# A decoder layer on one core: norms in place at its seams, a wider conditioning product, reordered first scores and eight output buffers

## The chip, the cores and the metric

The kernel runs on one NeuronCore of a Trainium2 chip. The metric is the device time of one execution in microseconds (us). Engines are called as in the profile: PE (TensorE, matmuls; PEld is its weight load), DVE (VectorE), ACT (ScalarE), POOL (GpSimd) and SP (SyncE, which here issues the DMA transfers). Each engine works through its own list of instructions in order, and they wait for each other by semaphores.

## The reference

One layer with D = 1024, for a prompt of 1024 tokens and 8 samples of one token, 1032 columns in all. Feed-forward width 2816. Cut to what matters:

```python
mod = (jax.nn.silu(c) @ w_ada + b_ada).reshape(c.shape[0], 9, 1, D_MODEL)   # conditioning
h = x * (1 + mod[:, 1]) + mod[:, 0]
x = layer_norm(ALPHA * x + 0.5 * mod[:, 2] * swiglu(h, ffn1_wg, ffn1_wu, ffn1_wd), ln_g[0], ln_b[0])
h = x * (1 + mod[:, 4]) + mod[:, 3]
out = mixer(h)               # dilated attention (8 heads), windowed GQA with sinks (8 heads)
x = layer_norm(ALPHA * x + mod[:, 5] * out, ln_g[1], ln_b[1])
h = x * (1 + mod[:, 7]) + mod[:, 6]
x = layer_norm(ALPHA * x + 0.5 * mod[:, 8] * swiglu(h, ffn2_wg, ffn2_wu, ffn2_wd), ln_g[2], ln_b[2])
```

`c` has nine rows (one for the prompt, eight for the samples), `w_ada` is 1024 x 9216. Everything is float32, the outputs too: the last x, transposed back to tokens, and the new keys and values.

## The kernel before, in words

Activations lie transposed: a partition is a feature, a column a token. The 1032 columns make three groups of 344 (`TG`, `NG`); the last group ends with the eight samples. A float32 product is three matmuls on parts rounded high and low, `Whi*Hhi + Whi*Hlo + Wlo*Hhi` (`mm3`, L209 to L213). ACT makes the high parts of weights and inputs, POOL the low parts of weights (L313), DVE the low parts of inputs.

A feed-forward network runs over 11 chunks. A chunk has six units (two column tiles of the hidden width by three groups): 48 matmuls for gate and up, `Hhi` and `Hlo` times weights, then SiLU on ACT (L393), the product GF on DVE (L427), its high part on ACT (L399) and low part on POOL (L472). Then come 24 "downs" of six matmuls, which DVE adds to the residual Y (L434). Gate and up of a unit use one of two pairs of PSUM banks, so unit i + 2 waits for GF of unit i. A chunk's six weight pieces come through a ring of three buffers RAW, fetched by SP in the order s = 0 to 5 (L305); ACT splits pieces 0 and 1 of the next chunk right behind unit 2 of this one (L309), ahead of the SiLU of unit 3. The chunks of FFN1 are chunk 0, a loop of three turns over two chunks each (chunks 1 to 6), and 7 to 10 written out; FFN2 has a loop of one chunk.

Conditioning. The first 2048 columns come before FFN1 (L502). The rest is done inside FFN1, in groups: `ada_fetch` (SP) brings each 512-column tile of `w_ada` in two halves of 1 MB into buffers ADA, `ada_pe` (L541) multiplies a half, tile i on the PE columns 32i to 32i + 31, all into bank 7, and `ada_dve`, `ada_turn_pe` and `ada_turn_dve` bring the sum out, transpose it and add the bias. A second half's fetch waits for the first half's product, since the buffers are the same. ADA lies over NT, scratch of the layer norms' inputs.

Seams. At each of `ln[1]` (FFN1 to projection), `ln[2]` (mixer to FFN2) and `ln[3]` (FFN2 to output) the engines hand a group around: PE sums for the mean, DVE centers Y (L654), ACT squares (L732), PE sums for the variance (L639), ACT takes the root (L736, after a table load), DVE inverts it (L671), multiplies Y by gain and 1/std into NT (L690), ACT adds the shift and rounds (`Hhi`, L750), DVE forms `Hlo` (L703). The normalized Y of the residual is made apart: DVE multiplies (L720), ACT adds (L727). For the first input (`init`) there is no norm: NT on DVE (L685), then Hlo (L706).

Attention starts with the samples' new keys (`samp_new_dve`: L1472 to L1482, the last of it a fill of PZ, which waits for the stores of keys and values), then units of scores (PE L968, DVE L1002 with a running maximum U_NEG). The samples' own chain ends with their values (PE L1418).

The output transposes Y on PE (L2000) block by block of 128 tokens, ACT copies one half of a block (L1567), DVE the other (L1570), and SP stores it from one of four buffers (L1663).

Of the kernel before, what the change touches and what calls it, by code (L numbers as in the profile page):

```python
# [9 lines left out]
P = 128  # L10
# [104 lines left out]
def build(nc, io):  # L115

    ctx = ExitStack()
    with ctx:
# [60 lines left out]
        for i in range(3):  # L179
            ADA.append(arena.at(f"ADA{i}", [P, KT // 2, 512], F32, o)); o += 2 * KT * 512  # L180
# [39 lines left out]
        ada_in = [sem(f"ada_in{i}") for i in range(3)]  # L220
# [51 lines left out]
        ln_samp, ln_samp_hi, ln_scaled_y = (sem(x) for x in ("ln_samp", "ln_samp_hi", "ln_scaled_y"))  # L272
# [128 lines left out]
        def refill_after(units, i):  # L401

            last = max(n for n, (j, g) in enumerate(units) if j == 0)
            return range(0, 2) if i == last else range(2, 6) if i == len(units) - 1 else ()

        def ffn_act(act, x, r, ub, db, units, more, before=UNIT_D, done=0, norm=None, proj=False):

            for i, (j, g) in enumerate(units):
# [12 lines left out]
                if norm is not None and 1 <= i < 4:  # L421
                    norm_y_act(act, norm, i - 1)
# [17 lines left out]
        def ffn_dve(dve, x, r, ub, db, units, ada=(), before=None, norm=None, down0=0, done=0):  # L440

            for i in range(done, len(units)):
                if before is not None and (not done and i < NG):
                    norm_y(dve, before, i)
                gf_dve(dve, x, ub + i, i)
                if before is not None and done and i <= NG:
# [4 lines left out]
            if len(ada) == 2:  # L451
                ada_turn_dve(dve, *ada[-1][:2])
                dve.wait_ge(ada_evac, 2 * ada[-1][0] + 7)
                prep_gate(dve, 2, 0.5)
            for g in range(len(units) // 2):
# [4 lines left out]
                for d in range(KT):  # L460
                    v = KT * g + d
                    if norm is not None and v == 2 * KT + 4:
                        center(dve, norm, 1)
# [3 lines left out]
                    if d == 2 and g == 0 and turns and len(ada) == 1:  # L467
# [1555 lines left out]
```

## Time and profile before

| what | value |
|---|---|
| median of 3 runs | 2281.07 us (2275.48 to 2281.56) |
| profiled execution | 2280.34 us, its span 2278.5 us |
| PE busy | 2171.7 us, 95% of the span |
| DVE, ACT, POOL busy | 800.7, 568.0, 624.1 us |
| granted PE clock, mean | 0.982 |
| moved by DMA | 171.36 MB |

The profile covers one execution. Busy shares are averages over stages of different kind. The timeline gives for each instruction or run of instructions its start, its duration, the tiles and, in brackets, how long the engine stood before it and what released it. PEclk is the granted clock as a part of 2.4 GHz; 0.5 is the lower level, 1.2 GHz.

### The profile page before, as it was taken

Reading aid. Unit: us, or ns where it says so; the run is one execution under the profiler, and the core shown is the slowest. Engines: PE = TensorE matmul, PEld = TensorE weight load, DVE = VectorE, ACT = ScalarE, POOL = GpSimd, SP = SyncE. Lnnn points to the kernel's source line nnn. Section 1 sums busy time; section 2 is a strip of 40 time slices with the busy share of each in tenths; the row PEclk is TensorE's granted clock in tenths of the full one; section 3 lists DMA queues with packets and bytes.
Section 4 is the critical chain, followed back from the end, with each engine's and each line's share of the span. In section 5 each row is a group of like instructions: output and inputs, shape, how many; then the busy total and the mean of one; then the engine's idle time right before and its main releaser. Section 6 shows DMA issues by size and latency. Waiting matters only on the chain.

```text
span 2278.5 us, 33154 instructions
## 1 busy us (share of the span) xinstructions
PE 2171.7 (95%) x13244; PEld 1990.6 (87%) x13244; DVE 800.7 (35%) x1763; ACT 568.0 (25%) x1072; POOL 624.1 (27%) x397
## 2 busy tenths in 40 slices
PE   6999999999999999999789889989999999999996
PEld 2899999999999997998644459889999999999995
DVE  1432212321123339102455652762222212222228
ACT  2211121111111114322355550351111121111114
POOL 1422232223232230133233342132323232323210
PEclk8999999999999999999989999999999999999999
DMA  8463213222121020422442012111111111111001
GB/s 287 158 203 111 93 38 111 93 93 88 61 95 54 28 56 1 157 62 88 143 140 84 1 38 65 38 38 56 45 48 50 42 47 45 54 38 55 28 1 75
DMA packets 167775, 171.36 MB, mean 75 GB/s; under 512 B 14235, under 2 KB 130699, under 8 KB 167157
## 3 DMA queue, kind: packets, MB, share of 16 engines
q1 hardware_dynamic: 167668, 169.84, 23.0%
q8 instruction: 80, 1.31, 0.2%
q14 instruction: 27, 0.21, 0.0%
HBM read 156.91 MB, written 19.20 MB: 77 GB/s over the span
## 4 chain that ended last, share of the span: by engine, by line
PE 87%; DVE 7%; SPq 2%; ACT 2%; issue 1%; DMA 1%; POOL 0%; DVEq 0%; ACTq 0%
PE psum L211 26%; PE psum L213 25%; PE psum L212 25%; PE psum L1075 2%; PE psum L541 2%; PE psum L1134 1%; PE psum L976 1%; PE psum L639 1%; PE psum L1431 1%; SPq L494 1%; DVE NT L690 1%; DVE Hlo L703 1%; DVE RSTD L671 1%; PE psum L968 1%; DVE Y L654 1%
## 5 line engine op out<-in xcount | busy, mean ns | idle before, releaser
L211 PE MATMUL psum<-Hhi,Whi 128*128 128x344 f32 x2736 | 882.9, 323 | 26.7 <-DVE GF L427 9.9
L213 PE MATMUL psum<-Hhi,Wlo 128*128 128x344 f32 x2736 | 878.8, 321 | 0.0
L212 PE MATMUL psum<-Hlo,Whi 128*128 128x344 f32 x2736 | 878.2, 321 | 0.0
L313 POOL TENSOR_TENSOR Wlo<-RAW,Whi 128x1024 fp32r<-128x1024 f32 x158 | 393.1, 2507 | 690.4 <-ACT Whi L309 689.7
L211 PEld LDWEIGHTS psum<-Hhi,Whi 128*128 128x128 f32 x2736 | 519.2, 190 | 37.4 <-issue 22.5
L213 PEld LDWEIGHTS psum<-Hhi,Wlo 128*128 128x128 f32 x2736 | 518.9, 190 | 0.0
L212 PEld LDWEIGHTS psum<-Hlo,Whi 128*128 128x128 f32 x2736 | 518.2, 189 | 0.3
L427 DVE TENSOR_TENSOR GF<-SIL,psum 128x344 f32<-128x344 f32 x132 | 67.7, 513 | 898.3 <-ACT SIL L393 898.2
L434 DVE SCALAR_TENSOR_TENSOR Y<-psum,G,Y 128x344 f32<-128x344 f32 (+1 forms) x528 | 300.9, 572 | 181.4 <-PE psum L213 181.4
L211 PE MATMUL psum<-Ghi,Whi 128*128 128x344 f32 x1056 | 341.4, 323 | 9.8 <-DVE Y L434 5.3
L212 PE MATMUL psum<-Glo,Whi 128*128 128x344 f32 x1056 | 338.8, 321 | 0.0
L213 PE MATMUL psum<-Ghi,Wlo 128*128 128x344 f32 x1056 | 338.1, 320 | 0.0
L472 POOL TENSOR_TENSOR Glo<-GF,Ghi 128x344 fp32r<-128x344 f32 x132 | 125.8, 953 | 725.1 <-ACT Ghi L399 725.1
L309 ACT ACTIVATE Whi<-RAW 128x1024 fp32r<-128x1024 f32 x158 | 159.5, 1048 | 521.0 <-PE psum L213 461.2
L393 ACT ACTIVATE SIL<-psum 128x344 f32<-128x344 f32 x132 | 60.3, 457 | 692.0 <-PE psum L213 692.0
L211 PEld LDWEIGHTS psum<-Ghi,Whi 128*128 128x128 f32 x1056 | 198.5, 188 | 19.5 <-issue 7.5
L213 PEld LDWEIGHTS psum<-Ghi,Wlo 128*128 128x128 f32 x1056 | 199.5, 189 | 0.0
L212 PEld LDWEIGHTS psum<-Glo,Whi 128*128 128x128 f32 x1056 | 199.0, 188 | 0.4
L1075 PEld LDWEIGHTS psum<-ident,SLOT 128*128 128x128 f32 x408 | 47.8, 151 | 55.0 <-POOL SLOT L1063 29.8
L399 ACT ACTIVATE Ghi<-GF 128x344 fp32r<-128x344 f32 x132 | 65.0, 492 | 87.2 <-DVE GF L427 86.3
L1075 PE MATMUL psum<-ident,SLOT 128*128 128x128 f32 x408 | 66.7, 302 | 18.4 <-POOL SLOT L1063 10.3
L1063 POOL TENSOR_SCALAR SLOT<-SLOT,U_RDEN 128x128 f32<-128x128 f32 (+7 forms) x64 | 47.0, 748 | 82.7 <-DVE U_RDEN L1048 82.7
(196 smaller groups left out, 1309.3 us busy)
## 6 DMA issues: line engine op xcount, KB each, us to landing
ADA<-in_w_ada SPq DMA_DIRECT2D x38, 1024.0 KB, 9.2
RAW<-in_ffn_wg SPq DMA_DIRECT2D x44, 512.0 KB, 3.9
RAW<-in_ffn_wu SPq DMA_DIRECT2D x44, 512.0 KB, 3.7
RAW<-in_ffn_wd SPq DMA_DIRECT2D x44, 512.0 KB, 3.7
RAW<-in_w_in SPq DMA_DIRECT2D x36, 256.0 KB, 3.4
SK<-in_cache_a_k SPq DMA_DIRECT2D x24, 256.0 KB, 3.4
SK<-in_cache_a_v SPq DMA_DIRECT2D x24, 256.0 KB, 3.8
joint_rows<-joint_heads SPq DMA_DIRECT2D x1, 4608.0 KB, 28.0
```

Source lines behind the costliest of these rows:

```text
L211: pe.matmul(out, whi, xhi, start=first, stop=False)
L212: pe.matmul(out, whi, xlo, start=False, stop=False)
L213: return pe.matmul(out, wlo, xhi, start=False, stop=last)
L309: act.activation(Whi[slot][:, :, :], RAW[raw][:, :, :], ACT.Copy).then_inc(W[phase].hi, 1)
L313: pool.tensor_tensor(Wlo[slot][:, :, :], RAW[raw][:, :, :], Whi[slot][:, :, :].bitcast(F32), ALU.subtract).then_inc(W[phase].ready, 1)
L393: act.activation(SIL[i % 2][:, :], bank[2 * (i % 2)][:, 0:TG], ACT.Silu).then_inc(x.silu_done, 1)
L399: act.activation(Ghi[j][:, group(g)], GF[i % 2][:, :], ACT.Copy).then_inc(x.g_hi, 1)
L427: dve.tensor_tensor(GF[i % 2][:, :], SIL[i % 2][:, :], bank[2 * (i % 2) + 1][:, 0:TG], ALU.mult).then_inc(x.gf_done, 1)
L434: last = dve.scalar_tensor_tensor(Y[:, d, cols], bk[:, 0:n], G9[:, d, 0:1], Y[:, d, cols], ALU.mult, ALU.add)
L472: pool.tensor_tensor(Glo[j][:, group(g)], GF[i % 2][:, :], Ghi[j][:, group(g)].bitcast(F32), ALU.subtract).then_inc(x.g_ready, 1)
L1063: pool.tensor_scalar(s, s, U_RDEN[:, u % 3, e:e + 1], 1.0, ALU.mult, ALU.mult).then_inc(normed, 1)
L1075: last = pe.transpose(bank[4 + p % 2][:, j * P:(j + 1) * P], slot(u, e)[:, c:c + P], ident[:, :])
```

## The change

1. Conditioning products have four column tiles in place of three: four groups in place of five, both halves of a group in the same chunk, in chunks 0 to 3 (first half ahead of unit 3, second after unit 5). There are four ADA buffers, and `modrow` and its transposes have 128 rows. The two-chunk loop of FFN1 becomes a loop over chunks 1 to 3 with conditioning and one over 4 to 9 without.
2. Seams. Y is multiplied by 1/std in place, in two halves (`scaled`); `input_dve` then makes NT and Hlo in turns, one k after the other; ACT rounds `Hhi` straight from Y with gain and shift. The residual's Y is wholly ACT's in `ln[2]` and `ln[1]`. The square root's table is loaded early (`load_sqrt`), the second group's center moves behind the downs, the first unit takes gate and up in turns over k, and the SiLU and GF of unit 1 are done before the loop over units (in chunk 0 of both networks). In FFN2's first chunk the refill of s = 0 and 1 goes to the end.
3. Attention. `samp_new_dve` stands behind the first scores, the fill of PZ in `samp_prob_dve`, one part of the samples' transposes a unit later.
4. Output. Eight buffers, half-blocks of 256 KB stored one by one; blocks 5 to 8 (the last is the samples) are transposed k by k behind the last group's norm; the root of group 2 stands ahead of the second group's normalization on ACT.

```diff
-        for i in range(3):
+        for i in range(4):
             ADA.append(arena.at(f"ADA{i}", [P, KT // 2, 512], F32, o)); o += 2 * KT * 512
...
-            for i in range(3):
-                sp.wait_ge(ada_done, 3 * q + i + 1)
+            for i in range(4):
+                sp.wait_ge(ada_done, 4 * q + i + 1)
                 sp.dma_start(ADA[i][:, :, :], wada[:, 4 * half:4 * half + 4, bass.ds((base + i) * 512, 512)]
                              ).then_inc(ada_in[i], 16)
...
             for k in range(4):
-                for i in range(3):
+                for i in range(4):
                     ins = pe.matmul(bank[MISC][32 * i:32 * i + 32, :], siluT[:, 4 * half + k, :], ADA[i][:, k, :],
...
+        def scaled_at(n, g, half):
+            return 2 * (NG * n.i + g) + half + 1
+
         def scaled(dve, n, g):
...
+            for half in range(2):
+                y = Y[:, 4 * half:4 * half + 4, group(g)]
+                dve.tensor_tensor(y, y, RSTD[g][:, :].unsqueeze(1).to_broadcast([P, KT // 2, TG]),
+                                  ALU.mult).then_inc(ln_scaled, 1)
+
+        def input_dve(dve, n, g):
...
+            for k in range(KT + 1):
+                if k < KT:
+                    step = dve.tensor_scalar(NT[g % 2][:, k, 0:cols], Y[:, k, own], A9[:, k, 0:1], B9[:, k, 0:1],
                                              ALU.mult, ALU.add)
...
+                if k:
+                    dve.wait_ge(ln_hi, n.k_at(g, k - 1))
+                    dve.wait_ge(ln_input, n.k_at(g, k - 1))
+                    dve.tensor_tensor(Hlo[:, k - 1, own], NT[g % 2][:, k - 1, 0:cols],
+                                      Hhi[:, k - 1, own].bitcast(F32), ALU.subtract).then_inc(ln_lo, 1)
...
+        def norm_y_act(act, n, g):
+            act.wait_ge(ln_lo, n.k_at(g, KT - 1))
             for k in range(KT):
                 y = Y[:, k, group(g)]
-                last = act.activation(y, y, ACT.Identity, bias=yv[:, 1, k:k + 1])
+                last = act.activation(y, y, ACT.Identity, bias=yv[:, 1, k:k + 1], scale=yv[:, 0, k:k + 1])
...
+        def load_sqrt(act):
+
+            act.activation(epst[:, 1:2], epst[:, 0:1], ACT.Sqrt)
...
-            ffn_fetch_chunk(sp, ffn[1], 2)
-            ada_fetch(sp, 7, 3, 1)
-            with sp.Fori(2, 4) as g:
-                ffn_fetch_chunk(sp, ffn[1], 2 * g - 1)
-                ada_fetch(sp, 3 * g + 4, 2 * g, 0)
-                ffn_fetch_chunk(sp, ffn[1], 2 * g)
-                ada_fetch(sp, 3 * g + 4, 2 * g + 1, 1)
-            for half in range(2):
-                ffn_fetch_chunk(sp, ffn[1], 7 + half)
-                ada_fetch(sp, 15, 8 + half, half)
-            with sp.Fori(9, CH) as c:
+            ada_fetch(sp, 8, 3, 1)
+            with sp.Fori(2, 4) as c:
+                ffn_fetch_chunk(sp, ffn[1], c)
+                ada_fetch(sp, 3 * c + 5, 2 * c, 0)
+                ada_fetch(sp, 3 * c + 5, 2 * c + 1, 1)
+            with sp.Fori(4, CH) as c:
                 ffn_fetch_chunk(sp, ffn[1], c)
...
-            with pe.Fori(1, 4) as g:
-                ffn_pe(pe, ffn[1], 2 * g - 1, 6 * (2 * g - 1), UNIT_D * (2 * g - 1), FULL, ((g, 3 * g + 4, 0),))
-                ffn_pe(pe, ffn[1], 2 * g, 6 * (2 * g), UNIT_D * (2 * g), FULL, ((g, 3 * g + 4, 1),))
-            for c in (7, 8):
-                ffn_pe(pe, ffn[1], c, 6 * c, UNIT_D * c, FULL, ((4, 15, c - 7),))
-            ffn_pe(pe, ffn[1], 9, 54, 9 * UNIT_D, FULL)
+            with pe.Fori(1, 4) as c:
+                ffn_pe(pe, ffn[1], c, 6 * c, UNIT_D * c, FULL, ((c, 3 * c + 5, 0), (c, 3 * c + 5, 1)))
+            with pe.Fori(4, CH - 1) as c:
+                ffn_pe(pe, ffn[1], c, 6 * c, UNIT_D * c, FULL)
...
             square(act, ln[3], 2)
             out_half(act, 0, 1)
             out_half(act, 1, 1)
+            std(act, ln[3], 2)
             input_hi(act, ln[3], 1)
-            std(act, ln[3], 2)
-            out_half(act, 2, 1)
+            for b in range(2, 5):
+                out_half(act, b, 1)
             input_hi(act, ln[3], 2)
```

SP's queue from the end of chunk 1's fetches into those of chunk 2, before (L305 weights RAW, L531 conditioning weights ADA; `ada_done` counts products of conditioning tiles):

```order
L305 DMA RAW_57<-in_ffn_wd 128x1024 [waits ffn1_w_ready]
L305 DMA RAW_58<-in_ffn_wd 128x1024 [waits ffn1_w_ready]
L531 DMA ADA_87<-in_w_ada 128x4x512 [waits ada_done]
L531 DMA ADA_88<-in_w_ada 128x4x512 [waits ada_done]
L531 DMA ADA_89<-in_w_ada 128x4x512 [waits ada_done]
L1610 UNCONDITIONAL_BRANCH
L1610 ISA
L305 ISA [waits ffn1_w_ready]
L305 DMA RAW_56<-in_ffn_wg 128x8x128
```

The same place now (L537 is the conditioning fetch, L1628 and L1629 spread bias tables):

```order
L537 DMA ADA_89<-in_w_ada 128x4x512 [waits ada_done]
L537 DMA ADA_90<-in_w_ada 128x4x512 [waits ada_done]
L1628 DMA bias_rows<-bias_heads 128x3072 [waits bias_out]
L1629 DMA joint_rows<-joint_heads 128x9216
L537 DMA ADA_87<-in_w_ada 128x4x512 [waits ada_done]
L537 DMA ADA_88<-in_w_ada 128x4x512 [waits ada_done]
L537 DMA ADA_89<-in_w_ada 128x4x512 [waits ada_done]
L537 DMA ADA_90<-in_w_ada 128x4x512 [waits ada_done]
L1631 UNCONDITIONAL_BRANCH
L1631 ISA
L305 ISA [waits ffn1_w_ready]
L305 DMA RAW_56<-in_ffn_wg 128x8x128
```

Before, a chunk's weights were followed by one half of three tiles; now by two halves of four, the second of which waits for the first's products in the same chunk. Chunk 0 had both halves before too, of three tiles each.

DVE at the first seam, from group 0's reciprocal on, before (RSTD is 1/std, A_64 and B_65 gain and shift):

```order
L671 RECIPROCAL RSTD_92<-RSTD_92 128x344 [waits ln_std]
L690 SCALAR_TENSOR_TENSOR NT_90<-Y,A_64,RSTD_92 128x344 [waits ln_centered,ln_rstd]
L690 SCALAR_TENSOR_TENSOR NT_90<-Y,A_64,RSTD_92 128x344 x7
L703 SCALAR_TENSOR_TENSOR Hlo<-NT_90,B_65,Hhi 128x344 [waits ln_hi] x8
L654 TENSOR_TENSOR Y<-Y,psum 128x8x344 [waits ln_mean]
L671 RECIPROCAL RSTD_93<-RSTD_93 128x344 [waits ln_std]
L690 SCALAR_TENSOR_TENSOR NT_91<-Y,A_64,RSTD_93 128x344 [waits ln_centered,ln_rstd]
```

And now:

```order
L674 RECIPROCAL RSTD_93<-RSTD_93 128x344 [waits ln_std]
L679 TENSOR_TENSOR Y<-Y,RSTD_93 128x4x344 [waits ln_centered,ln_rstd]
L679 TENSOR_TENSOR Y<-Y,RSTD_93 128x4x344
L694 TENSOR_SCALAR NT_91<-Y,A_64,B_65 128x344 [waits ln_scaled]
L694 TENSOR_SCALAR NT_91<-Y,A_64,B_65 128x344
L703 TENSOR_TENSOR Hlo<-NT_91,Hhi 128x344 [waits ln_input,ln_hi]
L694 TENSOR_SCALAR NT_91<-Y,A_64,B_65 128x344
L703 TENSOR_TENSOR Hlo<-NT_91,Hhi 128x344 [waits ln_input,ln_hi]
```

The two batches of eight became a product in place in two halves, and pairs of NT and Hlo, of which each waits for ACT's `Hhi` of that k. Seven more such pairs follow, then the center of group 2.

DVE at the start of the attention, before (NEW and SNEWT are the samples' new keys' scores, PZ the filled tile, L1002 the scores of the first unit):

```order
L1472 TENSOR_TENSOR NEW<-RS 8x512 [waits kv_turned]
L1474 TENSOR_TENSOR NEW<-RS 8x256 x2
L1478 TENSOR_REDUCE SNEWT<-NEW 8x16 [waits samp_dve]
L1482 MEMSET PZ 128x2048 [waits k_stored2,k_stored3,k_stored1,out_stored,k_stored0,samp_dve]
L991 TENSOR_SCALAR nsink<-sinkb 128x8 [waits bb_in,s_done,samp_dve]
L1002 ISA SLOT_121,U_NEG<-psum,BIASB,nsink 128x128 [waits nsink_set]
```

Now the scores come at once (L1013), and this stands behind the second unit's:

```order
L1013 ISA SLOT_129,U_NEG<-psum,BIASB,nsink 128x256
L1013 ISA U_NEG 128x1
L1028 TENSOR_TENSOR U_SINK<-U_NEG,sinkb 128x8 [waits s_read]
L1484 TENSOR_TENSOR NEW<-RS 8x512 [waits kv_turned]
L1486 TENSOR_TENSOR NEW<-RS 8x256 x2
L1490 TENSOR_REDUCE SNEWT<-NEW 8x16 [waits samp_dve]
L1057 TENSOR_TENSOR U_DEN<-U_DEN,U_SINK 128x8 [waits sink_exp,exp_done,samp_dve]
L1059 RECIPROCAL U_RDEN<-U_DEN 128x8 [waits den_sum]
```

And the fill of PZ, some fifty rows further on:

```order
L1059 RECIPROCAL U_RDEN<-U_DEN 128x8 [waits den_sum]
L1115 COPY PTB_140<-psum 128x512 [waits t_done]
L1516 MEMSET PZ 128x2048 [waits k_stored3,k_stored2,out_stored,k_stored1,k_stored0]
L1518 TENSOR_TENSOR SV_161<-SV_161 64x1 [waits samp_act,samp_dve]
L1519 RECIPROCAL SV_161<-SV_161 64x2 [waits samp_dve]
```

The samples' step moved behind two units of scores, and the fill with its wait for five kinds of stores (k_stored, out_stored) further behind.

## Rows read from the trace of the kernel before

**Rows 1.** Page, parts 1 (busy us, share, instructions) and 4 (chain).

```profile
PE 2171.7 (95%) x13244; PEld 1990.6 (87%) x13244; DVE 800.7 (35%) x1763; ACT 568.0 (25%) x1072; POOL 624.1 (27%) x397
...
PE 87%; DVE 7%; SPq 2%; ACT 2%; issue 1%; DMA 1%; POOL 0%; DVEq 0%; ACTq 0%
```

**Rows 2.** PE's waits: us in total, times, longest us.

```profile
PE psum L2000 <- ACT Y L752: 7.7, 2, 5.9
...
PE psum L968 <- DVE U_NEG L1002: 7.3, 1, 7.3
...
PE psum L1418 <- DVE DN L1513: 5.6, 1, 5.6
...
PE psum L211 <- issue: 3.8, 2, 2.0
```

**Rows 3.** Timeline of ACT, SiLU of unit 0: start, duration, tile [idle <-releaser].

```profile
151.47 0.46 ACT L393 ACTIVATE SIL<-psum 128x344 f32<-128x344 f32 x1 [5.59 <-PE psum L213]
...
223.13 0.46 ACT L393 ACTIVATE SIL<-psum 128x344 f32<-128x344 f32 x1 [5.59 <-PE psum L213]
...
299.04 0.46 ACT L393 ACTIVATE SIL<-psum 128x344 f32<-128x344 f32 x1 [9.46 <-PE psum L213]
...
1629.30 0.46 ACT L393 ACTIVATE SIL<-psum 128x344 f32<-128x344 f32 x1 [5.59 <-PE psum L213]
...
1697.21 0.46 ACT L393 ACTIVATE SIL<-psum 128x344 f32<-128x344 f32 x1 [5.59 <-PE psum L213]
```

**Rows 4.** Timeline of PE: first product, half in chunk 0, back edge.

```profile
37.85 3.63 PE L502 MATMUL psum<-ADA,siluT 128*32 128x512 f32 x16 [0.39 <-DVE modT L517]
...
87.69 3.63 PE L541 MATMUL psum<-ADA,siluT 128*32 128x512 f32 x24
...
289.56 0.42 PE L211 MATMUL psum<-Hhi,Whi 128*128 128x344 f32 x1 [2.03 <-issue]
```

**Rows 5.** Lines of DVE: count, busy us, mean ns, idle before.

```profile
L720 DVE SCALAR_TENSOR_TENSOR Y<-Y,yv,RSTD 128x344 f32<-128x344 f32 x48 | 27.2, 641 | 0.0
...
L654 DVE TENSOR_TENSOR Y<-Y,psum 128x2752 f32<-128x2752 f32 x9 | 27.1, 3014 | 0.0
...
L690 DVE SCALAR_TENSOR_TENSOR NT<-Y,A,RSTD 128x344 f32<-128x344 f32 (+1 forms) x48 | 23.8, 568 | 0.1
```

**Rows 6.** Timeline of DVE, POOL, SP and PE up to the first half's fetch.

```profile
73.00 3.42 DVE L706 TENSOR_TENSOR Hlo<-NT,Hhi 128x336 fp32r<-128x336 f32 x8
...
57.26 4.05 POOL L313 TENSOR_TENSOR Wlo<-RAW,Whi 128x1024 fp32r<-128x1024 f32 x1 [12.57 <-ACT Whi L309]
...
76.45 1.48 SPq L531 DMA_DIRECT2D ADA<-in_w_ada  x3
...
78.41 0.42 PE L211 MATMUL psum<-Hhi,Whi 128*128 128x344 f32 x1 [4.28 <-DVE GF L427]
```

**Rows 7.** Timeline of SP, ACT and PE around chunk 0's second half.

```profile
91.34 1.47 SPq L531 DMA_DIRECT2D ADA<-in_w_ada  x3
...
106.42 0.44 ACT L393 ACTIVATE SIL<-psum 128x344 f32<-128x344 f32 x1
...
107.45 0.43 PE L211 MATMUL psum<-Hhi,Whi 128*128 128x344 f32 x1 [0.86 <-DVE GF L427]
```

**Rows 8.** Windows: busy of PE, PEld, DVE, ACT, POOL; PEclk, DMA share, GB/s.

```profile
80.00:85.00 5.00, 5.00 (x26) 5.00 (x26) 3.88 (x3) 0.49 (x1) 4.41 (x3) 0.76 1.04 394
...
290.00:294.00 4.00, 4.00 (x18) 4.00 (x18) 0.00 (x0) 0.00 (x0) 3.47 (x2) 0.58 0.42 124
```

**Rows 9.** Timeline of PE in the second seam.

```profile
1467.60 0.40 PE L211 MATMUL psum<-Hhi,Whi 128*128 128x344 f32 x1 [3.78 <-DVE Hlo L703]
...
1509.16 0.63 PE L211 MATMUL psum<-Hhi,Whi 128*128 128x344 f32 x1 [3.05 <-DVE GF L427]
```

**Rows 10.** Timeline of DVE at the attention's start.

```profile
1129.41 1.76 DVE L1482 MEMSET PZ<- 128x2048 f32 x1 [4.27 <-DMA out_bv_prompt<-VT]
```

**Rows 11.** Timeline of SP, the last transfer.

```profile
2276.25 0.30 SPq L1665 DMA_DIRECT2D out_y_sample<-OUTS  x1
```

More of the change, by code:

```diff
@@ L348, in up_pe @@
             pe.wait_ge(x.gf_done, u + 1)
+            if fresh and j == 0:
+                for k in range(KT):
+                    pe.wait_ge(ln_lo, INPUT[f"ffn{x.n}"].k_at(g, k))
+                    for bk, s in ((gate, 0), (up, 1)):
+                        last = mm3(pe, bk[:, 0:TG], Whi[s][:, k, :], Wlo[s][:, k, :],
+                                   Hhi[:, k, group(g)], Hlo[:, k, group(g)], k == 0, k == KT - 1)
+                last.then_inc(x.up_done, 1)
+                return
             for bk, s in ((gate, 2 * j), (up, 2 * j + 1)):
                 for k in range(KT):
-                    if fresh and j == 0:
-                        pe.wait_ge(ln_lo, INPUT[f"ffn{x.n}"].k_at(g, k))
                     last = mm3(pe, bk[:, 0:TG], Whi[s][:, k, :], Wlo[s][:, k, :],
@@ L403, in refill_after @@
             last = max(n for n, (j, g) in enumerate(units) if j == 0)
-            return range(0, 2) if i == last else range(2, 6) if i == len(units) - 1 else ()
+            if i == len(units) - 1:
+                return range(0 if last > NG else 2, 6)
+            return range(0, 2) if i == last and last < NG else ()
         def ffn_act(act, x, r, ub, db, units, more, before=UNIT_D, done=0, norm=None, proj=False):
@@ L807, in proj_head_pe @@
                 g, t = v // 4, v % 4
-                if v in (2,):
+                if v == 2:
                     var_pe(pe, n, 2)
+                if v == 1:
+                    continue
+                if v == 0:
+                    pe.wait_ge(W["proj"].ready, 4)
+                    for k in range(KT):
+                        pe.wait_ge(ln_lo, n.k_at(0, k))
+                        for t in range(2):
+                            last = mm3(pe, bank[head_bank(t)][:, 0:TG], Whi[t][:, k, :], Wlo[t][:, k, :],
+                                       Hhi[:, k, group(0)], Hlo[:, k, group(0)], k == 0, k == KT - 1)
+                            if k == KT - 1:
+                                last.then_inc(proj_done, 1)
+                    continue
                 if g == 0:
@@ L1503, in step @@
                 samp_step(dve, name, ins)
+            for b in range(4):
+                dve.wait_ge(k_stored[b], 32)
+            dve.wait_ge(out_stored, 16 * 6)
+            step("pz0", dve.memset(PZ[:, :, :, :], 0.0))
             dve.wait_ge(samp_act, 1)
```

292 lines of the change are left out of this document (145 added, 147 removed).

## Prediction

> **What bounds the kernel now.** I read the page's busy shares and its chain first. TensorE (PE) works 95% of the span and 87% of the chain that ended last is PE [rows 1], so an edit pays only where it takes work from PE or shortens a time in which PE stands. The list of PE's waits comes next: the reader is to see that these are few and that four of them bear on the edited code: two waits of 3.8 us in all for nothing that the profile shows, 7.3 and 5.6 us at the start of the attention, and 7.7 us at the output's transposes [rows 2]. Third, the distance between the SiLUs of the same unit in successive chunks says what a chunk costs. A chunk of FFN2, with no conditioning in it, takes 1697.21 - 1629.30 = 67.91 us; a chunk of FFN1 with one half of a conditioning product 223.13 - 151.47 = 71.66; the next, with a half, a turn and the back edge of the loop, 299.04 - 223.13 = 75.91 [rows 3]. Last, the timeline at each place that the change touches.
>
> The sum is made against the profiled execution, 2280.34 us (span 2278.5 and 1.84 around it). The median of the three runs, 2281.07, is 0.73 above that, and I add the sum to the median.
>
> **Conditioning products.** A half now has 24 matmul records and takes 3.63 us. The first product, only two column tiles wide, has 16 records and takes 3.63 us as well [rows 4]: the time goes with the steps over k and not with the width. So I take 3.63 us for four tiles; the upper bound, at the pace of a record, is 3.63 x 32/24 = 4.84. In the chunks a half costs 71.66 - 67.91 = 3.75. Ten halves become eight: -7.5. Five turns become four: a turn is what 75.91 - 71.66 = 4.25 leaves beside the back edge of 3.7 (next part), 0.5 us. Together **-8.0** (up to +2 with 4.84 for each half).
>
> **Back edges.** The FFN1 loop over two chunks has two back edges. At the first PE stood 2.03 us with no releaser [rows 4], and both waits make 3.8 us [rows 2]. From 290 to 294 the granted clock averaged 0.58, between the levels of 1.2 and 2.4 GHz, after it had been at full speed [rows 8]. Four us at 0.58 lose 4 x 0.42 = 1.7 us, so that edge costs 2.03 + 1.7 = 3.7, and two cost 3.8 + 2 x 1.7 = 7.2. The body of that loop has 961 rows in PE's order. The change makes two loops of it, of 504 and 467 rows, with two and five back edges. FFN2's loop has 467 rows, and its chunk of 67.91 us [rows 3] shows no stall; 504 is close to that and far from 961. I take **-7.2**; if the 504-row loop stalls, its two edges give all of it back (0).
>
> The Trainium skill, page "Runtime: NRT & Kernel Launch", section "Instruction fetch mechanics", says that a taken branch to a target outside a small window of prefetched pages costs a stall for the fetch. By that rule, read strictly, all seven new edges would stall and the sum would be 26 us higher. The trace agrees for the two edges of the long loop and not for FFN2's eight, which have bodies of 467 rows.
>
> **Weights behind the conditioning in SP's queue.** This is the largest loss. A chunk's first half is multiplied before unit 3, and its second half can be fetched only after that, into the same buffers. In the changed order the next chunk's first two weights stand behind both halves in chunks 0 to 3. ScalarE splits these two weights ahead of the SiLU of unit 3, and PE needs that SiLU's product before unit 5. Before, this order existed in chunk 0 alone, with 3 MB: fetch issued at 91.34, SiLU of unit 3 at 106.42, PE at unit 5 0.86 us late at 107.45 [rows 7]. The DMA engines moved 394 GB/s while only conditioning weights were fetched [rows 8], so the fourth MB takes 2.7 us more, and PE waits 0.86 + 2.7 = about 3.6 us in each of chunks 1 to 3. What is queued behind the late split on ScalarE is SiLU 3 and 4; the downs come after and are not hit. After an idle of 3.78 us in seam 2 [rows 9], as after the 2.03 us back edge, I expect the same loss of clock, 1.7: 5.3 each, **+16** for three chunks. Bounds: +6 (DMA freer than in chunk 0, no loss of clock), +21 (a second wait at the next unit).
>
> **Chunk 0.** Two things move. The first half's fetch waits for the initial layer input's last product, because its buffers lie over that scratch. Before, VectorE ended the batch that began at 73.00 and SP issued at 76.45 [rows 6]; PE took the half at 87.69 without waiting [rows 4]. Now VectorE interleaves the two operations per k with ScalarE between, and does GF of unit 0 early; GpSimd's splits, 4.05 us each [rows 6], lie beside it. I put the issue at about 79. Four MB (4.19 million bytes) at 394 GB/s are 10.6 us, and a transfer's start about 2 us (the last one of the program was issued at 2276.25 and the span ended at 2278.5 [rows 11]): landed at 91.6, against 87.69: +3.9. PE's units 0 to 2, freed of the 4.28 us wait at 78.41 [rows 6], finish early and then stand for the fetch, and lose 1.7 to the clock. The second half adds 2.7 and another 1.7 as above. Together **+10** (+3, if units and fetch both come early, to +11).
>
> **Seams.** A norm of a group had two batches of eight on VectorE, L690 of 568 ns each (24 us in six groups, so 4.0 us per group) and L703 of the same kind. Now a product in place in two halves, as large as a center (L654, 3.01 us), then eight and eight plain operations, 3.4 us for the second kind [rows 5, 6] and at most that for the first: 9.5 against 8.0. That makes the first seam's later groups late by 1.5 us on VectorE, and the mean of group 2 with them: **+1.5** (0 to +3). What VectorE loses there, L720 (27.2 us in two seams [rows 5]), lies beside PE's projection in the first seam and is worth nothing there; ScalarE takes it over.
>
> In the second seam it did matter: GF waited for a SiLU, which stood behind ScalarE's wait for L720; PE waited 3.05 us for that GF, and 3.78 us for the first Hlo [rows 9]. Without L720 the 3.05 us and their clock loss go, also a wait for an evacuation later; GF of unit 1 now stands behind the whole input of group 2, a new wait of about 4 us with work still to do from other groups. **-4** (-7 to +1).
>
> **Attention.** PE waited 7.3 us for the first running maxima (U_NEG) [rows 2], because VectorE did the samples' step first and then a fill of 1.76 us that had waited 4.27 us for stores [rows 10]. Both now come after the first scores. Of 4.27 + 1.76 = 6.0 us most returns: **-5.5**; -3.5 if the samples' chain, which ends in PE's 5.6 us wait [rows 2], comes later by the same amount, -7 if that wait shrinks too.
>
> **Output.** Before, the last blocks went through two pairs of banks and the transfers behind each other to 2276.25 [rows 11], after a wait of PE for the last normalization. Now all blocks have buffers and the last group is transposed k by k; but std of group 2 stands ahead of the second normalization on ScalarE, which delays it by about 4 us. I follow the chain to a last copy some 2 us earlier: **-1.7** (-4 to +1).
>
> Sum: -8.0 - 7.2 + 16 + 10 + 1.5 - 4 - 5.5 - 1.7 = +1.1. On the median that is **2282.2 us**.
>
> **Rivals.**
> First, slower: the 504-row loop stalls at its back edge. For it: it is longer than any body that the trace shows without a stall. Against it: it is much nearer to 467 than to 961. Price 2 x 3.7 = +7.4, and it decides when both edges stall: 2289.6. Chance 0.14. If every edge of both new loops stalls, seven times 3.7 make 26: 2308; chance 0.03, since FFN2's edges, with a body as long as the second loop's, speak against it. The second of these two is what the rule of the Trainium skill's page "Runtime: NRT & Kernel Launch" would give.
>
> Second, faster: the weights come in time. If the second half's 4 MB land about 3 us sooner than the chunk 0 row suggests (there other fetches were also queued), PE waits under 1 us in chunks 1 to 3 and loses no clock: +16 becomes +3, and chunk 0 +5 in place of +10: 2264. It decides where the wait is under 2 us. For it: chunk 0 is the only place that shows the order, and a busy one. Against it: the 0.86 us wait of PE there [rows 7] came with a MB less. Chance 0.20.
>
> Third, faster: the seams give more, -10 at seam 2 (no new wait) and -4 at the output: 2273.7. For it: the listed waits are all removed by name. Chance 0.11.
>
> Fourth, slower: GF of unit 1 behind the input of group 2 costs as much as the L720 did, and the samples' step moved behind the scores ends later: +8, 2290. Chance 0.10. That four tiles don't run side by side (+9.7, 2292) has 0.02, because two and three tiles cost the same.
>
> **How the numbers follow.** Forecast (within 0.3% of 2281, about 6.8 us, what a measurement of this kernel can tell from none; the three runs lie 6.1 us apart) 0.40; its own range 2275 to 2288. Faster by more: 0.20 + 0.11 = 0.31. Slower by more: 0.14 + 0.03 + 0.10 + 0.02 = 0.29. The range 2266 to 2294 leaves out the strict branch rule, half of the second rival and the sum of two slow rivals, about 0.18.
>
> **What would show it.** PE's waits in the profile after: in each of chunks 0 to 3 one wait of 3 to 4 us at L211 for GF ahead of unit 5, with a split of a weight waiting for its DMA on ScalarE before it; a wait of 8 to 11 us at the conditioning product in chunk 0, released by DMA; no wait with "issue" as releaser; the distance of SiLUs in chunks 4 to 9 at 67.9; PE's wait at the first scores under 2 us. I am wrong if the waits for GF in chunks 1 to 3 are absent or much longer, or if an idle at the back edges remains.

## Result and the profile after

The changed kernel takes 2285.33 us (median of 15 runs, 2282.54 to 2288.07), the kernel before, run beside it, 2276.69 (15 runs, 2270.29 to 2282.12). The ratio is 1.0038, 95% interval 1.0029 to 1.0048: slower by 8.6 us. The forecast was 2282.2 us, +1.1 on the median known then; the range held the time, the likeliest case (within 0.3%) just missed it. Part of that nearness is luck: the median known then, 2281.07 from three runs, is 4.4 us above that of the fifteen, and on 2276.69 the same sum would have given 2277.8.

The page of the profile after, parts 1 and 4, as in [rows 1]:

```profile
PE 2170.4 (95%) x13256; PEld 1990.0 (87%) x13256; DVE 781.9 (34%) x1709; ACT 580.8 (25%) x1071; POOL 610.2 (27%) x397
...
PE 84%; DVE 6%; DMA 3%; SPq 3%; ACT 2%; issue 2%; POOL 0%; DVEq 0%; ACTq 0%
```

PE's work is the same and its chain's share falls from 87% to 84%; DMA and SP's queue, 1% and 2% before, are on the chain with 3% each. PE's waits in the profile after (us in total, times, longest):

```profile
PE psum L211 <- DVE GF L436: 15.6, 5, 3.9
...
PE psum L547 <- DMA ADA<-in_w_ada: 9.8, 1, 9.8
...
PE psum L2032 <- ACT Y L746: 9.3, 2, 5.1
...
PE psum L979 <- DVE U_NEG L1013: 1.8, 2, 1.0
```

Of the four waits of [rows 2] that the change aimed at, three are gone or short: there is none for "issue" at L211 and none at the samples' values (5.6 us before), and the 7.3 us at the first scores are 1.8. The fourth, at the output's transposes, grew from 7.7 to 9.3. New are 9.8 us for conditioning weights and 15.6 in place of 9.9 us for GF. Timeline of ACT after, SiLU of unit 0 in chunks 1 to 5 of FFN1, as in [rows 3]:

```profile
166.68 0.46 ACT L400 ACTIVATE SIL<-psum 128x344 f32<-128x344 f32 x1 [5.59 <-PE psum L213]
...
248.95 0.46 ACT L400 ACTIVATE SIL<-psum 128x344 f32<-128x344 f32 x1 [5.59 <-PE psum L213]
...
330.39 0.46 ACT L400 ACTIVATE SIL<-psum 128x344 f32<-128x344 f32 x1 [5.59 <-PE psum L213]
...
412.69 0.46 ACT L400 ACTIVATE SIL<-psum 128x344 f32<-128x344 f32 x1 [5.59 <-PE psum L213]
...
480.60 0.46 ACT L400 ACTIVATE SIL<-psum 128x344 f32<-128x344 f32 x1 [5.59 <-PE psum L213]
```

Chunks 1 to 3 take 82.27, 81.44 and 82.30 us, chunk 4 and those behind it 67.91. Between unit 0 of chunk 1 and unit 0 of chunk 10 lie 650.1 us before (151.47 to 801.60) and 653.4 after (166.68 to 820.09).

The two profiled executions (spans 2278.5 and 2286.2) can be laid on each other at events that both have. They are one execution each; how far a stage differs between executions of the same code is said below where it matters. In us, after minus before, cumulative and by stage:

| event (before, after) | cumulative | stage | forecast |
|---|---|---|---|
| first matmul of FFN1 (56.20, 57.28) | +1.1 | +1.1 | 0 |
| SiLU, unit 0, chunk 1 (151.47, 166.68) | +15.2 | +14.1 | +10 |
| SiLU, unit 0, chunk 10 (801.60, 820.09) | +18.5 | +3.3 | -8.0 - 7.2 + 16 = +0.8 |
| samples' turn ahead of the scores (1123.65, 1141.19) | +17.5 | -1.0 | +1.5 |
| first variance of seam 2 (1453.14, 1466.68) | +13.5 | -4.0 | -5.5 |
| SiLU, unit 0, chunk 1 of FFN2 (1561.39, 1566.96) | +5.6 | -8.0 | -4 |
| SiLU, unit 0, chunk 10 of FFN2 (2172.53, 2178.10) | +5.6 | 0.0 | 0 |
| end (2278.5, 2286.2) | +7.7 | +2.1 | -1.7 |

### The profile page after: what moved, and what is told of

Its sections match the earlier page's. It is cut to its first block, busy times and chain, and to the rows that moved or that the text cites. A ratio compares the mean times of both kernels' runs of the same rounds, so it can differ in the third digit from the quotient of the medians.

```text
span 2286.2 us, 33442 instructions
## 1 busy us (share of the span) xinstructions
PE 2170.4 (95%) x13256; PEld 1990.0 (87%) x13256; DVE 781.9 (34%) x1709; ACT 580.8 (25%) x1071; POOL 610.2 (27%) x397
## 4 chain that ended last, share of the span: by engine, by line
PE 84%; DVE 6%; DMA 3%; SPq 3%; ACT 2%; issue 2%; POOL 0%; DVEq 0%; ACTq 0%
PE psum L211 24%; PE psum L213 24%; PE psum L212 24%; DMA RAW<-in_ffn_wu 2%; PE psum L1086 2%; PE psum L1145 1%; PE psum L547 1%; PE psum L987 1%; PE psum L644 1%; DMA ADA<-in_w_ada 1%; SPq L305 1%; PE psum L1443 1%; DVE NT L694 1%; SPq L500 1%; DVE Y L659 1%
## 5 line engine op out<-in xcount | busy, mean ns | idle before, releaser
L211 PE MATMUL psum<-Hhi,Whi 128*128 128x344 f32 x2736 | 884.0, 323 | 29.6 <-DVE GF L436 15.6
L313 POOL TENSOR_TENSOR Wlo<-RAW,Whi 128x1024 fp32r<-128x1024 f32 x158 | 379.2, 2419 | 742.8 <-ACT Whi L309 742.2
L211 PEld LDWEIGHTS psum<-Hhi,Whi 128*128 128x128 f32 x2736 | 519.8, 190 | 42.7 <-issue 23.5
L211 PE MATMUL psum<-Ghi,Whi 128*128 128x344 f32 x1056 | 339.7, 322 | 2.5 <-DVE Y L443 2.5
L211 PEld LDWEIGHTS psum<-Ghi,Whi 128*128 128x128 f32 x1056 | 198.0, 187 | 7.2 <-issue 3.4
```

The costliest lines, as they stand in the source:

```text
L211: pe.matmul(out, whi, xhi, start=first, stop=False)
L313: pool.tensor_tensor(Wlo[slot][:, :, :], RAW[raw][:, :, :], Whi[slot][:, :, :].bitcast(F32), ALU.subtract).then_inc(W[phase].ready, 1)
```

## Experiments

Runs 2 and 11 change the kernel before. The others change the changed kernel, run 10 in several places, and compare with 2285.33 us. Each ratio is to the kernel before on the same chip, run beside them; there it took 2276.7 to 2278.6 us, so a microsecond or two between medians of different runs shows nothing.

**1. Weight pieces first.** The theory was the order in SP's queue, its rival the bandwidth.

```diff
-                ffn_fetch_chunk(sp, ffn[1], c)
+                ffn_fetch_chunk(sp, ffn[1], c, range(2, 6))
                 ada_fetch(sp, 3 * c + 5, 2 * c, 0)
+                ffn_fetch_chunk(sp, ffn[1], c + 1, range(2))
                 ada_fetch(sp, 3 * c + 5, 2 * c + 1, 1)
```

(and the same in the chunks written out, 0, 1 and 4.)

> The changed kernel with one difference in SP's order: in chunks 0 to 3 the next chunk's weight pieces 0 and 1 are fetched ahead of the second conditioning half instead of behind it. Theory (queue order): PE's waits for GF ahead of unit 5, 3.6 to 3.9 us in each of the chunks 0 to 3, vanish with the clock loss behind them; the distance of chunks 1, 2 and 3 (82.3, 81.4, 82.3 us after the change) falls to 67.9 + 7.3 + 0.5 = 75.8, and the whole by about 24 us, to about 2261. Rival (bandwidth): the split waits because 5 MB have to pass in that stretch in any order; then the pieces land hardly earlier, or PE waits for the second half behind unit 5 instead, and the gain is under 6 us.

Measured: 2261.26 us, ratio 0.9926 (0.9909 to 0.9942), 24 us less. Timeline of ACT of this run, SiLU of unit 0 in chunks 1, 2 and 3:

```profile
163.22 0.46 ACT L400 ACTIVATE SIL<-psum 128x344 f32<-128x344 f32 x1 [5.59 <-PE psum L213]
...
239.12 0.46 ACT L400 ACTIVATE SIL<-psum 128x344 f32<-128x344 f32 x1 [5.59 <-PE psum L213]
...
315.02 0.46 ACT L400 ACTIVATE SIL<-psum 128x344 f32<-128x344 f32 x1 [5.59 <-PE psum L213]
```

Chunks 1 and 2 take 75.90 us each, to 0.1 us what 67.9 + two halves + a turn make. The queue's order was the cause; the same bytes in another order cost these chunks no wait. The forecast's price (5.3 us a chunk) was small for what came, 6.1 in chunks 1 to 3.

**2. Conditioning alone, on the kernel before.** The diff is that of the change for `ada_*`, ADA, `modrow` and the loops of FFN1; all else is the kernel before.

> The kernel before with the conditioning part alone: four column tiles, four groups in chunks 0 to 3, one-chunk loops; seams, attention and output as before. Theory (the loss is the conditioning's): chunks 1 to 3 take 82 us each and chunk 0 is 5 to 7 us longer than before, together +8 to +11 us, so that the other parts of the change give back little. Rival (the conditioning is a gain, the loss lies in the other parts): the fewer products and the missing back edges (-15) outweigh the waits and this kernel is faster than before by 3 us or more.

Measured: 2291.97 us, ratio 1.0057 (1.0040 to 1.0075): 13.4 us slower than before. The theory holds, by more than it said. In this run's profile chunks 1 to 3 take 81.2 to 81.6 us and the stretch from FFN1's first matmul to chunk 1 is 7.8 us longer than before; another 3.4 us lie ahead of FFN1, where the profiles shown here differ by up to 6.5 us (first matmul at 53.05 to 59.57). The other parts together are worth about 8.6 - 13.4 = -4.8 us, each measured against the kernel before beside it (-6.6 by the two medians).

**3. The root of group 2 back behind the normalization of group 1.**

```diff
-            std(act, ln[3], 2)
             input_hi(act, ln[3], 1)
+            std(act, ln[3], 2)
             for b in range(2, 5):
```

> The changed kernel with one pair swapped on ScalarE in the output: the root of group 2 stands behind the normalization of group 1 again. Theory: the normalization of group 1 starts at the end of its scaling, 2263.1, instead of 2266.0, and everything behind it moves forward by 2 to 4 us. Rival: the last blocks hang on the root of group 2, which then is as much later, and the end doesn't move (within 1 us).

Measured: 2287.23 us, ratio 1.0037 (1.0020 to 1.0053), no gain: the rival is right. PE's waits at the transposes in this run:

```profile
PE psum L2032 <- ACT Y L746: 5.0, 2, 4.2
...
PE psum L2032 <- DVE OUTT L1578: 4.6, 1, 4.6
```

The 9.3 us for ACT fell to 5.0, and 4.6 us for VectorE's copies came up, since those stand behind the scaling of group 2, which waits for the root. One swap moved the wait.

**4. Two chunks in PE's second loop.**

```diff
-            with pe.Fori(4, CH - 1) as c:
-                ffn_pe(pe, ffn[1], c, 6 * c, UNIT_D * c, FULL)
+            with pe.Fori(2, 5) as h:
+                ffn_pe(pe, ffn[1], 2 * h, 6 * (2 * h), UNIT_D * (2 * h), FULL)
+                ffn_pe(pe, ffn[1], 2 * h + 1, 6 * (2 * h + 1), UNIT_D * (2 * h + 1), FULL)
```

> The changed kernel with PE's second FFN1 loop (chunks 4 to 9) as three turns over two chunks, 934 rows of a body instead of 467; the other engines are untouched. Theory (length of the body decides): PE stands about 2 us with no releaser at the two back edges and loses 1.7 us to the clock at each, +7 us. Rival (the back edges cost what they cost before for another reason, the conditioning in that loop): 0.

Measured: 2291.60 us, ratio 1.0061 (1.0043 to 1.0078), +6.3. Timeline of PE of this run, the only two places with this releaser at L211:

```profile
541.25 0.42 PE L211 MATMUL psum<-Hhi,Whi 128*128 128x344 f32 x1 [1.90 <-issue]
...
680.65 0.42 PE L211 MATMUL psum<-Hhi,Whi 128*128 128x344 f32 x1 [1.74 <-issue]
```

The idle time of [rows 4] is back at both back edges, with nothing changed but the body's length and with no conditioning in the loop. The chunks with an edge take 71.65 and 69.92 us: the first lost clock too, the second its idle time alone.

**5. Early fetch in chunk 0.** Tile 3's buffer lies over no scratch of the first input, tile 2's over that of group 1.

```diff
-            sp.wait_ge(ln_lo, init.k_at(NG - 1, KT - 1))
-            ada_fetch(sp, 4, 0, 0)
+            sp.wait_ge(ada4_done, 2)
+            for i, g in ((3, None), (2, 1), (0, 2), (1, 2)):
+                if g is not None:
+                    sp.wait_ge(ln_lo, init.k_at(g, KT - 1))
+                sp.wait_ge(ada_done, i + 1)
+                sp.dma_start(ADA[i][:, :, :], wada[:, 0:4, (4 + i) * 512:(5 + i) * 512]).then_inc(ada_in[i], 16)
```

> The changed kernel with chunk 0's first conditioning half fetched in another order: tile 3, whose buffer lies over no scratch of the first input, right after the first products; tile 2 after group 1's input; tiles 0 and 1 after the last group's. Theory (the 9.8 us wait in chunk 0 is the time of 4 MB behind the scratch): only 2 MB remain to be moved at 83.7, the half starts at about 91 instead of 97.3, the wait falls to 3.5 us and the whole by about 6 us, to 2279. Rival (the wait is filled by something else, as the weights' splits or GF of unit 2, or the early transfer delays the first products and the input): less than 2 us.

Measured: 2279.36 us, ratio 1.0013 (1.0001 to 1.0025), -6.0. Timeline of PE, the first half in this run, and then SP and PE after the change, without the edit:

```profile
90.27 5.34 PE L547 MATMUL psum<-ADA,siluT 128*32 128x512 f32 x32 [4.23 <-issue]
```

```profile
83.70 20.92 SPq L537 DMA_DIRECT2D ADA<-in_w_ada  x8
...
97.30 5.02 PE L547 MATMUL psum<-ADA,siluT 128*32 128x512 f32 x32 [9.79 <-DMA ADA<-in_w_ada]
```

The half starts at 90.27 in place of 97.30 and the wait is 4.23 in place of 9.79 us. What ends the 4.23 us that are left the profile doesn't show.

**6. The samples' step in front of the scores again.**

```diff
             samp_keys_dve(dve)
+            samp_new_dve(dve)
             attention_dve(dve)
```

(with the fill of PZ in `samp_new_dve`, and `samp_rows_turn_pe` ahead of unit 2's turn.)

> The changed kernel with the samples' new scores and the fill of PZ in front of the first scores again, and the samples' turn at its old place. Theory (the reorder gained what the stage showed, 4.0 us from the attention's start to the second seam): PE waits some 7 us at the second scores again and the whole grows by 4 us, to 2289. Rival (the attention's gain came from elsewhere): no change within 1 us in that stage.

Measured: 2290.25 us, ratio 1.0056 (1.0038 to 1.0073), +4.9. PE's waits in this run:

```profile
PE psum L979 <- DVE U_NEG L1013: 8.5, 1, 8.5
...
PE psum L1429 <- DVE DN L1524: 4.7, 1, 4.7
```

The wait at the scores is back, longer than in [rows 2], and so is the one at the samples' values (L1429, 4.7 us). The stage from the samples' turn to the first variance takes 328.0 us in this run, and 327.1 to 329.5 in the three other profiles with the old order (before, runs 2 and 11). With the new order it takes 325.5 after the change and 319.9 to 325.5 in runs 1, 3 to 5 and 7 to 10. So the reorder gains, and the 4.0 us of the table are at the low end of what it gains.

**7. The refill of pieces 0 and 1 at its old place** in FFN2's first chunk (`refill_after` as before).

> The changed kernel with the refill of the weight pieces 0 and 1 in FFN2's first chunk at its old place, behind the last unit of the first column tile, not at the end. Theory A (that move is the larger part of the second seam's gain of 8 us): PE waits again for an evacuation of the downs behind a late SiLU of the last unit, 2.9 us and its clock loss, +4 us. Theory B (the gain comes from the norm of Y, which left VectorE): no wait returns, 0 to +1.

Measured: 2284.43 us, ratio 1.0032 (1.0022 to 1.0043), -0.9, which is no difference. Theory A falls.

**8. Output order.**

```diff
             square(act, ln[3], 0)
             load_sqrt(act)
-            square(act, ln[3], 1)
             std(act, ln[3], 0)
+            square(act, ln[3], 1)
...
-            std(act, ln[3], 2)
             input_hi(act, ln[3], 1)
+            std(act, ln[3], 2)
...
-            out_half(dve, 0, 0)
-            out_half(dve, 1, 0)
+            for b in range(4):
+                out_half(dve, b, 0)
             scaled(dve, ln[3], 2)
-            for b in range(2, TB + 1):
+            for b in range(4, TB + 1):
                 out_half(dve, b, 0)
```

> The changed kernel with three moves in the output: the root of group 0 ahead of the second square on ScalarE, the root of group 2 behind the normalization of group 1 (as before the change), and VectorE's copies of blocks 2 and 3 ahead of the scaling of group 2. Theory (the output's end hangs on a chain that goes through the order on ScalarE and VectorE together; one swap alone moved the wait to the copies): PE's waits at the transposes, 9.3 us, and for the copies, 4.6 us with the one swap, shrink together by 5 us, and the end comes 4 to 5 us earlier, 2281. Rival (the last transfers or the transposes at a low clock are the bound): 0 to -1.

Measured: 2280.43 us, ratio 1.0016 (1.0005 to 1.0028), -4.9. In this run ACT took the root of group 0 at 2238.60 and rounded group 0 at 2243.18; the last wait of PE is now that for the copy of block 4:

```profile
2265.65 5.74 PE L2043 MATMUL psum<-ident,Y 128*128 128x128 f32 x32 [5.74 <-DVE OUTT L1578]
```

**9. The gain's multiplication back on VectorE** in the second seam.

```diff
+                if before is not None and before.norm and 2 <= i < 5:
+                    norm_y_dve(dve, before, i - 2)
```

(`norm_y_dve` multiplies Y by the gain, eight operations per group; ACT adds only the shift, behind it.)

> The changed kernel with the multiplication of Y by the gain put back on VectorE in the second seam alone (eight operations per group behind GF of units 2 to 4, ScalarE adds the shift behind them, as before the change). Theory (the second seam's 8 us came from taking this off VectorE, ScalarE's chain of SiLU stood behind it): about 3.5 us per group on VectorE again ahead of SiLU and GF of units 3 to 5, PE waits for GF again at one or two units, +3 to +6 us from the first unit of FFN2 to chunk 1. Rival (the gain came from the early GF of unit 1, or from the interleaved first unit): the multiplication hides, within 1 us.

Measured: 2294.61 us, ratio 1.0072 (1.0055 to 1.0089), +9.3, of which the stage from seam 2's first variance to chunk 1 of FFN2 shows 6.4. Timelines of DVE and PE of this run, then of ACT and DVE after the change:

```profile
1527.21 0.51 DVE L436 TENSOR_TENSOR GF<-SIL,psum 128x344 f32<-128x344 f32 x1 [4.30 <-ACT SIL L400]
...
1527.64 3.22 DVE L719 TENSOR_SCALAR Y<-Y,yv 128x344 f32<-128x344 f32 x8
...
1535.17 0.51 DVE L436 TENSOR_TENSOR GF<-SIL,psum 128x344 f32<-128x344 f32 x1 [4.30 <-ACT SIL L400]
...
1544.17 0.66 PE L211 MATMUL psum<-Ghi,Whi 128*128 128x344 f32 x1 [4.72 <-DVE Y L443]
```

```profile
1517.59 4.62 ACT L717 ACTIVATE Y<-Y,yv 128x344 f32<-128x344 f32 x8
...
1522.58 0.51 DVE L436 TENSOR_TENSOR GF<-SIL,psum 128x344 f32<-128x344 f32 x1 [5.48 <-ACT SIL L400]
...
1529.62 0.51 DVE L436 TENSOR_TENSOR GF<-SIL,psum 128x344 f32<-128x344 f32 x1 [6.53 <-ACT SIL L400]
...
1537.16 0.51 DVE L436 TENSOR_TENSOR GF<-SIL,psum 128x344 f32<-128x344 f32 x1 [7.04 <-ACT SIL L400]
```

With the multiplication on VectorE, ACT's shift and the SiLUs of units 3 to 5 stand behind it, VectorE's GF comes every 7.96 us (1527.21 to 1535.17) and not every 7.04 to 7.54 (1522.58, 1529.62 and 1537.16), and PE waits 4.72 us for the first evacuation of the downs, which the change had removed. Laid on each other, the two profiles are level up to seam 2 (first variance at 1466.69 and 1466.68), and 6.4 of the 6.6 us between their spans come in this stage. The rest of the 9.3 is no cost of the edit: the profiled execution after the change, 2287.95 us, stands 2.6 above the median of its kernel.

**10. Together:** runs 1 and 5, and run 8 with VectorE's copy of block 4 also ahead of the scaling and the same swap of root and square in the first seam.

> The changed kernel with the three mended places together: weight pieces ahead of the second conditioning half (-24), chunk 0's early fetch of two tiles (-6), and the output's order (-5), the last with VectorE's copy of block 4 ahead of the scaling of group 2 too and with the root of group 0 ahead of the second square in the first seam as well (-1 to -2 each). Theory (the three are separate stretches and add up): 2285 - 24 - 6 - 5 - 2 = 2248, 28 us under the kernel before. Rival (with the queue mended the second half's fetch meets the early fetch's room, or another wait takes the place): above 2255.

Measured: 2247.61 us, ratio 0.9864 (0.9843 to 0.9885). The pieces add up: 29 us under the kernel before, 38 under the changed one. PE's waits left in this run at the first inputs of FFN1 (two of the three) and of the second seam, the variances, the output and the first conditioning half:

```profile
PE psum L211 <- DVE Hlo L703: 8.2, 3, 3.2
...
PE psum L644 <- ACT SQ L722: 7.1, 6, 2.6
...
PE psum L2051 <- ACT Y L746: 5.3, 1, 5.3
...
PE psum L547 <- issue: 4.4, 1, 4.4
```

**11. Conditioning alone with the pieces first, on the kernel before** (runs 1 and 2 together).

> The kernel before with the conditioning part alone, as in the second run, but the next chunk's weight pieces 0 and 1 ahead of the second half in SP's order. Theory: the waits in chunks 0 to 3 go as in the first run, so it falls from 2292 to about 2268, 9 us under the kernel before: the wider product is a gain by itself and the queue's order was the loss. Rival (the seams' part made the room that the reorder used): above 2280.

Measured: 2267.93 us, ratio 0.9954 (0.9938 to 0.9969). It falls by 24.0 us against run 2, as run 1 fell by 24.1 against the changed kernel. The four tiles and the short loops are a gain of 8.8 us by themselves; most of what the change lost was the place of two transfers in a queue (the rest lies in chunk 0, run 5, and in the output, run 8).

## Why the prediction came out as it did

**Weights behind the conditioning: right, a little small.** It was named as the largest loss, with its place, and the four waits came: 3.58, 3.87, 3.73 and 3.82 us in chunks 0 to 3. Timelines after, chunk 1, of SP, ACT and PE, and the window behind the wait (columns as in [rows 8]):

```profile
185.24 2.42 SPq L537 DMA_DIRECT2D ADA<-in_w_ada  x4
...
188.03 1.37 SPq L305 DMA_DIRECT2D RAW<-in_ffn_wg  x1
...
200.51 1.06 ACT L309 ACTIVATE Whi<-RAW 128x1024 fp32r<-128x1024 f32 x1 [17.29 <-PE psum L213]
...
202.38 1.06 ACT L309 ACTIVATE Whi<-RAW 128x1024 fp32r<-128x1024 f32 x1 [0.81 <-DMA RAW<-in_ffn_wu]
...
203.34 0.44 ACT L400 ACTIVATE SIL<-psum 128x344 f32<-128x344 f32 x1
...
204.38 0.65 PE L211 MATMUL psum<-Hhi,Whi 128*128 128x344 f32 x1 [3.87 <-DVE GF L436]
...
205.00:210.00 5.00, 5.00 (x21) 5.00 (x20) 0.51 (x1) 0.68 (x2) 3.08 (x3) 0.56 0.71 211
```

SP issued the second half at 185.24, and the pieces behind it at 188.03 and later; ACT's splits ended at 203.4, the SiLU followed, PE came 3.87 us late, for a forecast of 3.6. From 205 to 210 the granted clock averaged 0.56, near the lower level. Against the 75.90 us of run 1 the three chunks lost 6.1 us each on average, not 5.3: 3.8 of standing and 2.3 of clock, which the forecast had at 1.7 (5.5 to 6.4 in all in the other profiles with this order). Run 1 shows the cause.

**Conditioning products and back edges: right.** A half of four tiles takes 3.64 us in 32 records, as two and three tiles did [rows 4]. Timeline of PE after, the first half in chunk 1:

```profile
181.59 3.64 PE L547 MATMUL psum<-ADA,siluT 128*32 128x512 f32 x32
```

Without the waits (run 1) the stretch from chunk 1 to chunk 10 takes 635.1 us, 15.0 less than before, for a forecast of -8.0 - 7.2. No idle time without a releaser is left at L211, with bodies of 504 and 467 rows, and run 4 brings it back with 934. The rule of the Trainium skill, "Runtime: NRT & Kernel Launch", section "Instruction fetch mechanics", that a taken branch out of the prefetched pages stalls, agrees with bodies of 934 and 961 rows. For the seven edges of the shorter ones, which turned without idle time, it holds only if their targets still lay in the pages at hand, which no run here shows; with a stall at each of them it would have been 2308.

**Chunk 0: right in kind, 4 us small.** The step "I put the issue at about 79" failed: SP issued at 83.70, and the last group's products end there, 7 us after the batches of [rows 6]. Of the 7 us, 2.8 lie ahead of the input in this profile (VectorE's first product at 55.42, before at 52.59). The other 4.4 are the input itself, 28.3 us of VectorE's time for 23.8, with GF of unit 0 and handovers between VectorE and ACT in it. Also the half itself, after 9.79 us of waiting, ran 5.02 us and not 3.63. Run 2 has the four tiles with the old input; its timelines of SP and PE:

```profile
79.84 19.54 SPq L531 DMA_DIRECT2D ADA<-in_w_ada  x8
...
93.48 3.64 PE L541 MATMUL psum<-ADA,siluT 128*32 128x512 f32 x32 [1.46 <-DMA ADA<-in_w_ada]
```

There PE waits 1.46 us for the half, and the stage is 7.8 us longer than before, not 14.1. So most of the 9.79 us comes from the later fetch behind the new input, and less from the fourth MB; run 5 too shows that the wait hangs on that fetch.

**Seam 2: right in sign, half in size.** The new wait for GF of unit 1, put at about 4 us, is 0.58 (1513.72 in the profile after; 2.46 in the profiles of runs 1, 6 and 7, where the stage is no longer for it). Run 9 shows VectorE's multiplication to be the larger part, 6.4 us, run 7 that the refill is none of it. What the interleaved first unit and the early GF gave was not tried alone.

**Attention: right,** -4.0 for -5.5; run 6. The two waits shrank by 11.1 us, and part of that came back. PE's waits at the transposes of the next units, before and then after:

```profile
PE psum L1075 <- ACT PTB L1106: 0.5, 2, 0.3
```

```profile
PE psum L1086 <- ACT PTB L1117: 3.5, 2, 3.1
...
PE psum L1086 <- DVE PTB L1115: 3.2, 1, 3.2
```

These two are 6.7 us in place of 0.5; the forecast named no such wait.

**Output: no gain, wrong in sign in this pair of profiles.** The forecast saw the delay of the second normalization by the root of group 2 and still counted on an earlier last copy. Timelines of ACT, DVE, PE and SP after, then of PE before:

```profile
2245.68 2.50 ACT L722 ACTIVATE SQ<-Y 128x2752 f32<-128x2752 f32 x1 [6.27 <-DVE Y L659]
...
2265.58 0.55 ACT L726 ACTIVATE RSTD<-psum,epst 128x344 f32<-128x344 f32 x1 [4.03 <-PE psum L644]
...
2266.03 4.61 ACT L746 ACTIVATE Y<-Y,yv 128x344 f32<-128x344 f32 x8
...
2275.86 4.62 ACT L746 ACTIVATE Y<-Y,yv 128x344 f32<-128x344 f32 x8
...
2268.50 3.09 DVE L679 TENSOR_TENSOR Y<-Y,RSTD 128x1376 f32<-128x1376 f32 x2
...
2270.70 4.64 PE L2032 MATMUL psum<-ident,Y 128*128 128x128 f32 x24 [5.15 <-ACT Y L746]
...
2283.22 0.46 SPq L1592 DMA_DIRECT2D out_y_sample<-OUTS  x1
```

```profile
2267.58 3.31 PE L2000 MATMUL psum<-ident,Y 128*128 128x128 f32 x16 [5.88 <-ACT Y L752]
```

Two things failed in "I follow the chain to a last copy some 2 us earlier". The second group's center moved behind the downs, so square 1 ended at 2248.2 and the root of group 0 came behind it. And ACT normalized group 2 only at 2275.86, behind its copies of blocks 2 to 4, though VectorE had scaled it by 2271.6. Against that, PE's own downs ended 2.5 us sooner (first variance at 2237.74 before and 2240.79 after, +3.1 where chunk 10 began +5.6). The slow transposes behind PE's wait, 24 in 4.64 us, are nothing new: before, 16 took 3.31. Runs 3 and 8 show the order, of both engines together, to cost some 5 us. The sign itself is not clear of what executions differ by: from chunk 10 of FFN2 to the end the old output takes 106.0 us before and 108.9 and 109.6 in runs 2 and 11, the new one 108.1 after and 108 to 110 in runs 1, 4 to 7 and 9, which keep it.

**First seam:** -1.0 with the projection, for +1.5; not tried apart. The old first seam takes 319.5 and 321.2 us for this stretch in runs 2 and 11, 322.1 before and 321.1 after, so no difference is shown.

Sums: in this pair of profiles the terms' errors are +4.1 (chunk 0), +2.5 (chunks 1 to 9), +1.1 (before FFN1, no step names it), -2.5 (first seam), +1.5 (attention), -4 (seam 2) and +3.8 (output), +6.5 together, against 7.7 - 1.1 = 6.6. Those of chunk 0 and seam 2 stand in the other profiles too, and that of chunks 1 to 9 is +0.7 to +3.2 there; the others are within what executions of the same code differ by. Errors of both signs cancel in the sum, and that too is luck.

## What to carry to other kernels

A queue that is worked off in order has a due time for every entry: before moving a large transfer forward, look which small one behind it is due first, and price the wait by what the engine needs next. Here two pieces of 512 KB, moved ahead of 4 MB in each of four chunks, were worth 24 us of 2285. And where the end of a kernel is a relay of several engines, one swap tends to move the wait; the chain has to be put in order on all of them.

## What the runs showed of the hardware

- Column tiles run side by side: 2, 3 and 4 column tiles of 32 took 3.63, 3.63 and 3.64 us for the same steps over k.
- Loops of 467 and 504 rows turned without idle time of PE; loops of 934 and 961 rows cost 1.7 to 2.0 us of idle time per back edge, and at three of the four edges some 1.8 us of clock beside it (distance of the SiLUs, less that of a like chunk without an edge, less the idle time).
- After the wait of 3.87 us in chunk 1 the granted clock averaged 0.56 over 5 us. The chunk took 6.4 us more than in run 1 (82.27 for 75.90), so 2.5 us of that stall's price lie behind the stall.
